# Earlier first token copy, high products first in the gathering, and straight block code in the first expert round

### Which function is being tuned?

```python
def hierarchical_moe(h, w_coarse, b_coarse, w_fine, b_fine, w_gate, w_up, w_down):
    ...
    experts = grp[:, None] * EXPERTS_PER_GROUP + top_i.astype(jnp.int32)
    ...
    def run_block(args):
        tok, e = args
        xb = xf[tok]
        hid = jax.nn.silu(xb @ w_gate[e]) * (xb @ w_up[e])
        return hid @ w_down[e]
    ...
    y = jnp.zeros((n_tok, d), f32).at[buf_t].add(
        outs.reshape(cap, d).astype(f32) * buf_w[:, None])
```

### Which lines change?

On POOL, the first block's two copies are made before the table is waited for, at slot 0 and as soon as `xs_out` reaches 5 and 8. On TensorE, the high products of the first three tiles go ahead of the waits for `h2lo`; the wait for the table and the load of the block registers move from behind the gathering to between the two token halves of its last tile; and in the first round of experts (a Python integer `i`) the second and third blocks are written out behind one branch each, with one plain loop from the fourth. The other rounds and the other engines keep `further_windows`.

```diff
--- before.py
+++ after.py
@@ -1151,6 +1151,15 @@
             pool.memset(xsT[1][:, 3 * SLOTS:3 * SLOTS + WIN], 0.0).then_inc(sem("pad_zero"), 1)
 
             pool.wait_ge(*upto("pad_zero", 2))
+
+            def copy_part(n, at):
+                k0, k1 = ((0, 5), (5, KT))[n]
+                pool.tensor_copy(xw[:, k0 * WIN:k1 * WIN].rearrange("p (k s) -> p k s", s=WIN),
+                                 xs_view[n][:, :, bass.ds(at, WIN)]).then_inc(sem("xw"), 1)
+
+            for n in range(2):
+                pool.wait_ge(*upto("xs_out", (5, KT)[n]))
+                copy_part(n, 0)
             pool.wait_ge(*upto("tbl_ready"))
 
             def expert(i, par):
@@ -1163,23 +1172,22 @@
                     before = pool.value_load(tbl[0:1, bass.ds(i * NBUF + (WB_AT + par), 1)],
                                              min_val=0, max_val=MAXWIN)
 
-                    def gather(w, first=False):
+                    def gather(w):
                         at = nc.s_assert_within(
                             start + w * WIN, 0, SLOTS,
                             skip_runtime_bounds_check_because="32 w < count, start + count <= slots")
-                        for n, (k0, k1) in enumerate(((0, 5), (5, KT))):
-                            if first:
-                                pool.wait_ge(*upto("xs_out", k1))
+                        for n in range(2):
                             pool.wait_ge(*upto("gu_done" if n else "gu_half", before + w))
-                            pool.tensor_copy(xw[:, k0 * WIN:k1 * WIN].rearrange("p (k s) -> p k s", s=WIN),
-                                             xs_view[n][:, :, bass.ds(at, WIN)]).then_inc(sem("xw"), 1)
-
-                    gather(0, True)
+                            copy_part(n, at)
+
+                    if not (isinstance(i, int) and par == 0):
+                        gather(0)
                     further_windows(pool, windows, gather)
                     if par < NBUF - 1:
                         expert(i, par + 1)
 
-            with pool.Fori(0, NO // NBUF) as i:
+            expert(0, 0)
+            with pool.Fori(1, NO // NBUF) as i:
                 expert(i, 0)
 
 
@@ -2180,19 +2188,29 @@
                 pe.matmul(bank[3][:, :], ident[:, :], iot[:, :], start=True, stop=True)
             pe.wait_ge(*upto("gt2_band"))
 
-            def gather(k, t):
-                c = slice(t * D + k, (t + 1) * D, KT)
-                pe.matmul(gather_bank(k), h2_hi[:, c], Psel_r[:, t, :], start=(t == 0), stop=False)
-                return pe.matmul(gather_bank(k), h2_lo[:, c], Psel_r[:, t, :], start=False,
-                                 stop=(t == TT - 1))
+            def gather_high(k, t):
+                pe.matmul(gather_bank(k), h2_hi[:, t * D + k:(t + 1) * D:KT], Psel_r[:, t, :],
+                          start=(t == 0), stop=False)
+
+            def gather_low(k, t):
+                return pe.matmul(gather_bank(k), h2_lo[:, t * D + k:(t + 1) * D:KT], Psel_r[:, t, :],
+                                 start=False, stop=(t == TT - 1))
 
             pe.wait_ge(*upto("psel_ready", 1))
+            pe.wait_ge(*upto("h2tok", 4))
+            pe.wait_ge(*upto("counts_in"))
+            for k in range(3):
+                gather_high(k, 0)
             pe.wait_ge(*upto("h2lo", 3))
             for k in range(3):
-                gather(k, 0)
+                gather_low(k, 0)
             pe.wait_ge(*upto("psel_ready", TT))
+            for k in range(3):
+                gather_high(k, 1)
             pe.wait_ge(*upto("h2lo", 4))
-            for k in range(KT):
+            for k in range(3):
+                gather_low(k, 1).then_inc(sem("xs_done"), 1)
+            for k in range(3, KT):
                 if k == 4:
                     pe.wait_ge(*upto("counts_set", 3))
                     pe.matmul(bank[2][0:NE, 0:3], tri_lt[0:NE, 0:NE], counts3, start=True, stop=True
@@ -2201,10 +2219,14 @@
                     pe.wait_ge(*upto("perm_set", 2))
                     pe.matmul(table, ones[0:NE, 0:P], permv, start=True, stop=True
                               ).then_inc(sem("table_done"), 1)
-                if k >= 3:
-                    pe.wait_ge(*upto("xs_out", k - 2))
-                    gather(k, 0)
-                gather(k, 1).then_inc(sem("xs_done"), 1)
+                pe.wait_ge(*upto("xs_out", k - 2))
+                gather_high(k, 0)
+                gather_low(k, 0)
+                if k == KT - 1:
+                    pe.wait_ge(*upto("tbl_ready"))
+                    pe_now, pe_seen = expert_registers(pe)
+                gather_high(k, 1)
+                gather_low(k, 1).then_inc(sem("xs_done"), 1)
 
             def slot_rows():
 
@@ -2231,8 +2253,6 @@
                                            skip_group_check=True)
                 return mm
 
-            pe.wait_ge(*upto("tbl_ready"))
-            pe_now, pe_seen = expert_registers(pe)
             pe.wait_ge(*upto("xs_out", 6))
 
             def expert(i, par):
@@ -2296,7 +2316,19 @@
                         down_part(before + w)
                         pe.wait_ge(*upto("hid", before + w + 1))
 
-                    further_windows(pe, windows, further)
+                    if isinstance(i, int):
+                        with pe.If(windows > 1):
+                            further(1)
+                            with pe.If(windows > 2):
+                                further(2)
+                                with pe.If(windows > 3):
+                                    with pe.Fori(3, NWIN) as w:
+                                        with pe.If(windows > w):
+                                            further(nc.s_assert_within(
+                                                w, 3, NWIN - 1,
+                                                skip_runtime_bounds_check_because="w < windows <= NWIN"))
+                    else:
+                        further_windows(pe, windows, further)
                     down_part(before + windows, True)
                     if par < NBUF - 1:
                         expert(i, par + 1)
```

### What does the profiler show before the change?

How to read it: one execution, slowest core, us unless ns; L and a number is a source line. 1 busy time by engine, 2 the same in 40 slices (tenths; PEclk the granted TensorE clock), 3 DMA queues, 4 the chain that set the end, 5 groups by cost and what they waited for, 6 DMA issues and landing times.

```text
span 929.6 us, 20150 instructions
## 1 busy us (share of the span) xinstructions
PE 785.6 (85%) x7454; PEld 596.9 (64%) x7455; DVE 471.7 (51%) x816; ACT 401.0 (43%) x580; POOL 55.6 (6%) x147
## 2 busy tenths in 40 slices
PE   8999999999999999999989898688565566876564
PEld 7999789677888887979989754344232233433232
DVE  4665787757687763777894643233121212232123
ACT  7442666453443445657873523234222312332233
POOL 4010000000000000020230000000000000000000
PEclk9999999999999999999999999799788878788877
DMA  7876331648989836566449969999999999999995
GB/s 244 289 276 230 108 119 65 226 146 311 342 287 323 308 135 226 154 185 224 160 147 383 364 231 409 417 420 423 422 422 422 422 422 421 423 421 423 421 422 211
DMA packets 97627, 278.95 MB, mean 300 GB/s; under 512 B 9423, under 2 KB 69290, under 8 KB 80170
## 3 DMA queue, kind: packets, MB, share of 16 engines
q1 hardware_dynamic: 97290, 278.00, 77.8%
q10 hardware_dynamic: 288, 0.27, 0.1%
HBM read 277.19 MB, written 1.05 MB: 299 GB/s over the span
## 4 chain that ended last, share of the span: by engine, by line
PE 52%; DMA 23%; DVE 9%; SPq 7%; ACT 5%; issue 4%; DVEq 0%; POOL 0%; ACTq 0%; POOLq 0%
PE bank L2261 7%; DMA projR<-in_w_up 6%; SPq L892 6%; PE bank L1898 4%; PE bank L1900 4%; PE bank L1899 4%; PE bank L386 4%; PE bank L388 3%; PE bank L387 3%; PE bank L2282 3%; DMA Whi<-in_w_up 3%; DMA Wlo<-in_w_up 3%; DMA Wlo<-in_w_down 3%; DMA R<-in_w_down 3%; DMA Whi<-in_w_down 3%
## 5 line engine op out<-in xcount | busy, mean ns | idle before, releaser
L3118 DVE TENSOR_TENSOR V<-V,bank 64x256 f32<-64x256 f32 x34 | 14.4, 424 | 198.6 <-ACT V L1631 197.2
L2261 PE MATMUL bank<-Wlo,S 128*32 128x256 f32 x728 | 84.8, 461 | 28.3 <-DMA projR<-in_w_up 28.3
L386 PE MATMUL bank<-R_r,Whi_r 128*128 128x256 f32 x352 | 101.3, 288 | 2.7 <-DVE Whi_r L2326 2.3
L387 PE MATMUL bank<-R_r,Whi_r 128*128 128x256 f32 x352 | 99.6, 283 | 0.0
L2261 PE MATMUL bank<-Whi,S 128*32 128x256 f32 x712 | 71.3, 453 | 26.2 <-DMA Whi<-in_w_up 24.4
L319 ACT ACTIVATE Whi_r<-Wlo 128x1024 fp32r<-128x1024 f32 x62 | 62.2, 1051 | 57.2 <-PE bank L388 36.5
L1631 ACT ACTIVATE V<-bank 64x256 f32<-64x256 f32 x34 | 12.8, 376 | 167.2 <-PE bank L2261 167.2
L388 PE MATMUL bank<-R_r,Whi_r 128*128 128x256 f32 x288 | 81.5, 283 | 0.0
L2261 PEld LDWEIGHTS bank<-Wlo,S 128*32 128x32 f32 x728 | 38.9, 132 | 56.2 <-issue 47.3
L328 DVE TENSOR_TENSOR Whi_r<-Wlo,Whi_r 128x1024 fp32r<-128x1024 f32 x48 | 58.7, 1264 | 30.7 <-ACT Whi_r L319 30.7
L2562 DVE TENSOR_TENSOR Whi_r<-Wlo,Whi_r 128x1024 fp32r<-128x1024 f32 x44 | 52.8, 1220 | 37.9 <-ACT Whi_r L1349 37.9
(11 more groups left out here) (535 smaller groups left out, 1832.0 us busy)
## 6 DMA issues: line engine op xcount, KB each, us to landing
Wlo<-in_w_down SPq DMA_DIRECT2D x29, 1024.0 KB, 13.7
Wlo<-in_w_in SPq DMA_DIRECT2D x24, 1024.0 KB, 5.5
Wlo<-in_w_gate_up SPq DMA_DIRECT2D x22, 1024.0 KB, 7.8
Whi<-in_w_down SPq DMA_DIRECT2D x20, 1024.0 KB, 25.2
R<-in_w_down SPq DMA_DIRECT2D x18, 1024.0 KB, 25.4
Wlo<-in_w_ada SPq DMA_DIRECT2D x14, 1024.0 KB, 9.1
Whi<-in_w_gate SPq DMA_DIRECT2D x10, 1280.0 KB, 23.9
Wlo<-in_w_gate SPq DMA_DIRECT2D x9, 1280.0 KB, 24.6
```

The lines of the kernel that those rows point to most:

```text
L386: pe.matmul(o, w_hi[:, c], tile(x_hi, k), start=start, stop=False, skip_group_check=True)
L387: pe.matmul(o, w_hi[:, c], tile(x_lo, k), start=False, stop=False, skip_group_check=True)
L2261: mm = pe.matmul(gu_bank(w)[g * WIN:(g + 1) * WIN, 0:256], xw[:, k * WIN:(k + 1) * WIN], place[:, c:c + 256], start=(k == 0), stop=(k == K ...
```

### What were the times without the change?

| | |
|---|---|
| median of 3 runs | 931.76 us (930.82 to 933.03) |
| the profiled execution's own time | 931.3 us |
| its span in the trace | 929.6 us |
| TensorE busy | 785.6 us (85%) |
| VectorE busy | 471.7 us (51%) |
| ScalarE busy | 401.0 us (43%) |
| GpSimd (POOL) busy | 55.6 us (6%) |
| DMA | 278.95 MB, mean 300 GB/s |
| mean granted clock of TensorE | 0.936 |

### Did it help?

New time over old: 1.0141, so slower.

The changed kernel takes a median of 945.59 us (943.36 to 948.4, 6 runs) against 932.39 us of the kernel before, now from 6 runs as well (930.82 to 936.27): ratio 1.0141, 95% interval 1.0122 to 1.0161. It is 13.2 us slower; the forecast was 930.4 us with a range up to 931.8.

What follows compares the result with a forecast made beforehand. The prediction took the expert stage to be bound by its weight stream. Gains of 0.6 and 1.2 us less 0.9, plus 0.45 for buffers freed sooner, made about 1.4 us: 930.4 us, range 928.8 to 931.8.

Steps and rivals of the forecast that it cites:

- The straight code: Written-out first-round blocks: nothing removed ahead of expert 0's third block; buffers freed sooner later, half of 0.9 us counted, 0.45.
- The restart alone: Expert stage: the end moves almost only by what the DMA queue's new issue at 545.76 us moves.
- The gathering: TensorE's gathering ahead of expert 0's blocks: 0.6 + 1.2 - 0.9 = 0.9 us gained.
- the high products: In gathering, three high products go ahead of each of two waits on TensorE: 0.6 us gained.
- the early copy: At the end of gathering, TensorE starts at about 530.8 us instead of 532.00: 1.2 us gained.
- the register load: Inside the last gather product on TensorE: an estimated 0.9 us lost, with the branch.
- The other side: Ahead of 545.76 us: register load stalls 1.43 us, two block branches cost 1.2 us each; 933.8 us, chance of slower 0.06.

Runs made afterwards that it cites:

- gathering part alone: The changed kernel with the nested loops of the first round put back on TensorE, against the kernel before: 932.34 us against 932.95, ratio 0.9995.

### Why was the prediction wrong?

**The main cause.** TensorE ran out of instructions, the weight buffers came free late, and the weight stream fell some 13 us behind. The kernel took 945.59 us against 932.39. In the first round the second and third blocks and the loop of the fourth stand in the program for all three experts, which have three, two and one block. Experts 1 and 2 jump past bodies that they do not need, to code that has not been fetched. With four such bodies added behind the old loops of experts 1 and 2, and nothing executed in addition, the kernel took 951.57 us against 932.95; with only the needed blocks written out, and none to jump over, it took 931.44 us against 932.01; with the loops put back and the rest of the change kept, 932.34 us against 932.95. With the blocks written out for expert 0 alone, which executes them, it took 935.91 us against 932.95, so some 10 of the 13 us come with the copies at experts 1 and 2, which none of them executes. At expert 1 TensorE idled 4.92 us at the jump and 3.86 us inside a run of products, against 2.06 us before, and each of the two idles ended 2.5 us after a packet of instructions started on the DMA queue.

**The straight code.** The forecast held that it removes nothing ahead of expert 0's third block, and that later it frees buffers sooner, a gain of 0.45 us. The first half was right: the restart of the weight stream, counted from the last gate weights ahead of gathering, took 29.46 us with the change, 29.41 with its gathering part alone and 30.73 before. The second is the step that failed: the later buffers came free 8 to 15 us late. The forecast priced the branches and not the code between them, and so had the sign wrong. Even with no body to pass over there was nothing to gain: at expert 1 the loop's exit was hidden behind the VectorE and ScalarE chain from one down product to the next, 3.27 us with the loop and 3.21 without.

**The restart alone.** The forecast let the end move by what the restart of the weight stream at 545.76 us moves, and almost only by that. Wrong: the forecast took TensorE's idle time later in the stage for slack. In the first round it is none, because each buffer that TensorE frees is the next DMA issue: the DMA engines are busy at 0.65 from 560 to 580 us, 1.00 before. In the second round there is slack: the kernel before idles 3.65 and 2.63 us there in the same way while the stream keeps 418 GB/s. From 560 to 620 us the DMA engines moved 415 GB/s before and 319 after, which is 103 x 60 / 422 = 14.6 us of stream short of full rate against 1.0 us before. With the restart 1.3 us sooner that makes 13.6 - 1.3 = 12.3 us, and 13.2 were measured. The same sum for the four bodies that never execute (281 GB/s) gives 20.0 - 1.0 - 1.3 = 17.7 us, and 18.6 were measured; for blocks written out in expert 0 alone (388 GB/s) it gives 2.5 us, and 3.0 were measured.

**The gathering.** The forecast had 0.6 us from the high products, 1.2 us from the early copy, less 0.9 us for the register load: 0.9 us sooner. The direction was right, the terms were mis-sized. From ScalarE's first slot diagonal, a step just ahead of the gathering, to the first block's first product it is 12.21 us after and 13.48 before: 1.27 us sooner. The high products started 0.7 us sooner, but the first copy of a tile only 0.24 us (525.93 - 521.23 against 523.46 - 518.52), and the later tiles keep that pace: the wait for that copy now ends with VectorE, not with TensorE. The register load inside the last product cost 0.24 us, not 0.9 (0.97 us over its last three products against 0.73), so the end of gathering did not move (11.88 us in both). All of the gain is the early copy, which lets TensorE start while the last tile is still being copied. In the kernel's time it is hardly to be seen: the gathering part alone has a ratio of 0.9995, 0.9984 to 1.0007. That it did not come through whole goes with 378 GB/s from 560 to 580 us in that run, where before had 410, at a granted clock of 0.91 against 1.00; why the clock fell there was not settled.

**The other side.** A slower kernel was foreseen, at 933.8 us, by a register load of 1.43 us and a branch cost of 1.2 us twice ahead of the restart. The direction was right; the place (behind the restart), the mechanism (missing code) and the size (13 us) were not. The branches of the loop do cost 1.19 us at expert 0 and 2.06 at expert 1, but that is another price: the 1.19 us in the kernel before came with no packet of instructions at all.

**How far the cause is shown.** That passed-over code and not executed code costs the time is shown by the runs with bodies that never execute and by the run with none to pass over. Of the loss, the 3.0 us with expert 0 alone are not divided between its two executed copies and the loop that it passes over. That a jump's price is a wait for instruction packets is read from the times: every idle of TensorE above 2.4 us between 560 and 640 us, in all eight traces, ends 2.2 to 2.7 us after a packet starts. One of them stands inside a run of products in the run with only the needed blocks too, 2.78 us at 595.0 us, in the second round, and costs nothing there. The jumps over two and four such bodies at some 537 us are the exception, 3.65 us after the first of two packets; why is not settled. Nor is what decides when a target is still to be fetched, and how much: two bodies and four cost 5.32 and 4.79 us in one jump at 537 us, while those behind the loops of experts 1 and 2 raised the idle there from 2.06 to 8.15 us and left one of 9.62 us.

### What carries over to other kernels?

Where a block count is known only at run time, compare the code that a short count jumps over, not only the branches that a long count saves: a loop whose body stands once in the program was cheap to leave here (1.19 and 2.06 us), and copies behind conditions were paid for by the experts that do not need them. Look for "issue" idle inside a run of identical products; here that was an engine without code, and the start of a packet on the instruction queue 2.5 us before its end showed what it waited for. And idle time of an engine is slack only where nothing that it releases, a buffer here, starts the transfer that bounds the stage, or where enough transfers are already issued.

### What did the runs show of the hardware?

- A jump over two bodies (some 456 instructions) cost TensorE 5.32 us, over four 4.79 us, at a DMA share near 0.5. Two instruction packets of 16 KB each started in it, 3 us apart, and TensorE went on 3.65 us after the first.
- In the other idles above 2.4 us TensorE went on 2.2 to 2.7 us after a packet started: 2.6 us in the kernel before at 582.61 us with the DMA engines at a share of 1.01, 2.5 us in the changed kernel inside the run of products at a share of 0.36. I had expected that the load on the DMA engines sets this time; these show no such effect.
- The Trainium skill, "Runtime: NRT & Kernel Launch", section "Instruction fetch mechanics", says that a taken branch whose target is outside the fetched pages forces a fetch before execution goes on. The two idles above agree. It names this as one reason why kernels prefer full unrolling where possible. Here straight code without branches gained nothing (931.44 us against 932.01), and copies behind branches lost: 945.59 us with them, 932.34 with the nested loops.
- Idle time costs again in the clock: a block's gate and up products took 3.59 us at a granted clock of 1.00, the 2.4 GHz level, and 5.03 and 5.90 us right behind idles of 5.32 and 4.79 us, in stretches where the granted clock averaged 0.68 and 0.60. In the changed kernel a down product took 3.57 us at 0.50, the 1.2 GHz level, right behind 3.86 us of idle, against 1.93 us before.
